# DeltaNet matrices held as diagonal blocks, with the inverse built from 32x32 products on four tiles

### Which function is being tuned?

```python
def gated_delta_direction(q, k, v, g, beta):
    b, h, s, d = q.shape
    c = GDN_CHUNK
    nc = s // c
    q, k, v = (t.reshape(b, h, nc, c, d) for t in (q, k, v))
    g = g.reshape(b, h, nc, c)
    beta = beta.reshape(b, h, nc, c)
    gc = jnp.cumsum(g, axis=-1)
    idx = jnp.arange(c)
    incl = idx[:, None] >= idx[None, :]
    strict = idx[:, None] > idx[None, :]
    gdiff = gc[..., :, None] - gc[..., None, :]
    decay = jnp.where(incl, jnp.exp(jnp.where(incl, gdiff, 0.0)), 0.0)
    k_beta = k * beta[..., None]
    lmat = jnp.where(strict, jnp.einsum('bhnid,bhnjd->bhnij', k_beta, k) * decay, 0.0)
    rhs = jnp.concatenate([v * beta[..., None], k_beta * jnp.exp(gc)[..., None]], axis=-1)
    sol = lax.linalg.triangular_solve(lmat + jnp.eye(c, dtype=F32), rhs, left_side=True, lower=True)
    u_val, w_dec = sol[..., :d], sol[..., d:]
    attn = jnp.einsum('bhnid,bhnjd->bhnij', q, k) * decay
    q_dec = q * jnp.exp(gc)[..., None]
    g_last = gc[..., -1]
    k_state = k * jnp.exp(g_last[..., None] - gc)[..., None]

    def step(state, inp):
        q_n, u_n, w_n, a_n, ks_n, gl_n = inp
        v_new = u_n - jnp.einsum('bhcd,bhde->bhce', w_n, state)
        o_n = jnp.einsum('bhcd,bhde->bhce', q_n, state) + jnp.einsum('bhij,bhje->bhie', a_n, v_new)
        state = state * jnp.exp(gl_n)[..., None, None] + jnp.einsum('bhcd,bhce->bhde', ks_n, v_new)
        return state, o_n

    to_scan = lambda t: jnp.moveaxis(t, 2, 0)
    xs = (to_scan(q_dec), to_scan(u_val), to_scan(w_dec), to_scan(attn), to_scan(k_state), to_scan(g_last))
    _, o = lax.scan(step, jnp.zeros((b, h, d, d), F32), xs)
    return jnp.moveaxis(o, 0, 2).reshape(b, h, s, d)
```

### Which lines change?

A unit now takes 64 columns instead of 128: each half of the partitions holds its own chunk's 64x64 matrix. The rows of cumulated gates and of write strengths are made by GpSimd as a masked 128x1024 operand each, and one matmul of 512 columns per direction sums it; before, each unit had a product of its own. The decay is clamped by a mask before the exponential, so the mask after it goes. Score products and the products with the inverse become twice as many products of 64x64. The inverse is built up to blocks of 32 by products of 32x32, four of them on the four diagonal 32x32 tiles of the array (levels 1 to 4), and the last level joins two blocks of 32 by one pair of such products. Levels 1 to 4 work on two groups (the directions) in place of four.

```diff
@@ -196,13 +214,15 @@
...
-        units = lambda m: m.rearrange("p (u k) -> p u k", k=P)
-        decay, lT, inv, invT = (units(m[:, :]) for m in (m1, m2, m3, m4))
-        low = units(xn[:, :, :].rearrange("p t k -> p (t k)"))
-        prod = units(rpb)
+        units = lambda m: m.rearrange("p (u k) -> p u k", k=CHUNK)
+        blocks_of = lambda m: m.rearrange("p (u k) -> p u k", k=BLK)
+        decay, decay_beta, lT, invT_chunk = units(m1[:, 0:1024]), units(m1[:, 1024:2048]), units(m2[:, 0:1024]), units(m4[:, 1024:2048])
+        gsum, bsum = units(xnT[:, 4:8, :].rearrange("p c t -> p (c t)")), units(xn[:, 1, :])
+        l_blk, inv, invT, prod = blocks_of(m2[:, 1024:1536]), blocks_of(m3[:, 0:512]), blocks_of(m1[:, 1024:1536]), blocks_of(rpb[:, 0:512])
+        low = [blocks_of(xn[:, t, 0:512]) for t in range(2)]
...
-        wT = m2[:, 0:1024].rearrange("p (d t f k) -> p d t f k", d=2, t=TT, f=2)
+        wT = m2[:, 0:1024].rearrange("p (a d t f k) -> p a d t f k", a=2, d=2, t=TT, f=2)
...
@@ -463,14 +486,11 @@
...
-                for d in range(2):
-                    for par in range(2):
+                for summed, made in ((gsum, gsum_ready), (bsum, bsum_ready)):
+                    for d in range(2):
+                        pe.wait_ge(made, 2 * (d + 1))
...
-                        for t in range(TT):
-                            for f in range(2):
-                                k = 2 * t + f
-                                mm = pe.matmul(b[:, k * P:(k + 1) * P], g4[:, t, d, 2 * f + par:2 * f + par + 1].to_broadcast([P, P]), tri[:, d, :],
-                                               start=True, stop=True)
+                        mm = pe.matmul(b[:, :], blocks, summed[:, 8 * d:8 * d + 8, :].rearrange("p u k -> p (u k)"), start=True, stop=True)
...
@@ -517,27 +537,19 @@
...
-                for which in (2, 0):
-                    for par in range(2):
-                        b = fill("v")
-                        r0 = par * HD
-                        for t in range(TT):
-                            for f in range(2):
-                                k = 2 * t + f
-                                mm = pe.matmul(b[:, k * P:(k + 1) * P], qkT[r0:r0 + HD, 2 + f, t * P:(t + 1) * P],
-                                               qkT[r0:r0 + HD, which + f, t * P:(t + 1) * P], start=True, stop=True)
-                        end("v", mm)
...
-                b4 = unit_col(BETA)
-                for d in range(2):
-                    for par in range(2):
-                        b = fill("v")
-                        for t in range(TT):
-                            for f in range(2):
-                                k = 2 * t + f
-                                mm = pe.matmul(b[:, k * P:(k + 1) * P], b4[:, t, d, 2 * f + par:2 * f + par + 1].to_broadcast([P, P]), ident,
-                                               start=True, stop=True)
-                        end("v", mm)
+                pair = [fill("v"), fill("v", 1)]
+                for w, which in enumerate((2, 0)):
+                    for t in range(TT):
+                        for f in range(2):
+                            k = 4 * w + 2 * t + f
+                            for h in halves_of:
+                                tokens = slice(t * P + h.start, t * P + h.stop)
+                                for par in range(2):
+                                    r0 = par * HD
+                                    mm = pe.matmul(pair[par][h, k * CHUNK:(k + 1) * CHUNK], qkT[r0:r0 + HD, 2 + f, tokens],
+                                                   qkT[r0:r0 + HD, which + f, tokens], start=True, stop=True)
+                                    if k == 7 and h.start:
+                                        end("v", mm)
...
@@ -554,40 +566,52 @@
...
-                for q in range(4):
-                    pe.wait_ge(inv0_ready, q + 1)
-                    b = fill("a")
-                    for k in range(4):
-                        mm = pe.transpose(b[:, k * P:(k + 1) * P], invT[:, 4 * q + k, :], ident)
-                    end("a", mm, f"inv{q}")
-                    done[f"inv0{q}"] = done[f"inv{q}"]
+                def block_products(r, d, lhsT, rhs, name):
...
+                    b = fill(r)
+                    for k in range(8):
+                        u = 8 * d + k
+                        for q in quarters_of:
+                            mm = pe.matmul(b[q, k * BLK:(k + 1) * BLK], lhsT[q, u, :], eye_blk[q, :] if rhs is None else rhs[q, u, :], start=True, stop=True)
+                    end(r, mm, name)
...
+                for d in range(2):
+                    pe.wait_ge(inv0_ready, d + 1)
+                    block_products("a", d, invT, None, f"inv{d}")
+                    done[f"inv0{d}"] = done[f"inv{d}"]
...
-                for n in range(1, LEVELS):
-                    pe.wait_ge(low_ready, 2 * n)
-                    for q in range(4):
-                        need(f"inv{q}")
-                        b = fill("a")
-                        for k in range(4):
-                            u = 4 * q + k
-                            mm = pe.matmul(b[:, k * P:(k + 1) * P], low[:, u, :], inv[:, u, :], start=True, stop=True)
-                        end("a", mm, f"prod{q}")
-                        if q == 3:
-                            filled[f"low_used{n}"] = filled["prod3"]
-                    for q in range(4):
-                        need(f"prod{q}")
+                for n in range(1, LEVELS - 1):
+                    for d in range(2):
+                        pe.wait_ge(low_ready, 2 * (n - 1) + d + 1)
+                        need(f"inv{d}")
+                        block_products("a", d, low[n % 2], inv, f"prod{d}")
+                    filled[f"low_used{n}"] = filled["prod1"]
+                    for d in range(2):
+                        need(f"prod{d}")
...
-                            need(f"invT{q}")
-                        if n < LEVELS - 1:
-                            b = fill("v")
-                            for k in range(4):
-                                u = 4 * q + k
-                                mm = pe.matmul(b[:, k * P:(k + 1) * P], invT[:, u, :], prod[:, u, :], start=True, stop=True)
-                            end("v", mm, f"inv{q}")
-                        b = fill("v")
-                        for k in range(4):
-                            u = 4 * q + k
-                            mm = pe.matmul(b[:, k * P:(k + 1) * P], prod[:, u, :], invT[:, u, :], start=True, stop=True)
-                        end("v", mm, f"invT{q}")
+                            need(f"invT{d}")
+                        block_products("v", d, invT, prod, f"inv{d}")
+                        block_products("v", d, prod, invT, f"invT{d}")
...
+                need("inv1")
+                other = lambda d: slice((1 - d) * BLK, (2 - d) * BLK)
+                b = fill("a")
+                for k in range(8):
+                    for hf in range(2):
+                        for d in range(2):
+                            src, dst = quarters_of[2 * hf + d], quarters_of[2 * hf + 1 - d]
+                            mm = pe.matmul(b[dst, k * BLK:(k + 1) * BLK], lT[src, 8 * d + k, other(d)], inv[src, 8 * d + k, :], start=True, stop=True)
+                end("a", mm, "joined")
+                need("joined")
+                need("invT1")
+                b = fill("a")
+                for k in range(8):
+                    for hf in range(2):
+                        for d in range(2):
+                            src, dst = quarters_of[2 * hf + d], quarters_of[2 * hf + 1 - d]
+                            mm = pe.matmul(b[src, k * BLK:(k + 1) * BLK], prod[dst, k, :], invT_chunk[dst, 8 * d + k, other(d)], start=True, stop=True)
+                end("a", mm, "inverse")
...
@@ -598,22 +622,25 @@
...
-                need("invT3")
+                need("inverse")
...
-                        u = 8 * d + k
-                        mm = pe.matmul(b[:, k * HD:(k + 1) * HD], invT[:, u, :], vbeta[:, u, :], start=True, stop=True)
+                        for h in halves_of:
+                            mm = pe.matmul(b[h, k * HD:(k + 1) * HD], invT_chunk[h, 8 * d + k, :], vbeta[h, 8 * d + k, :], start=True, stop=True)
...
+                pair = [fill("a"), fill("a", 1)]
...
-                    b = fill("a")
-                    for par in range(2):
-                        for t in range(TT):
-                            for f in range(2):
+                    for t in range(TT):
+                        for f in range(2):
+                            k = 4 * d + 2 * t + f
+                            for par in range(2):
...
-                                mm = pe.matmul(b[par * HD:(par + 1) * HD, (2 * t + f) * P:(2 * t + f + 1) * P], kdec[:, u, :], invT[:, u, :],
-                                               start=True, stop=True)
-                    end("a", mm, "wT")
```

(168 more changed lines are left out.)

### What did one profiled run look like?

The page is one execution under the profiler, slowest core; times in us unless marked ns, Lnnn a source line. Parts: engine busy times, 40 slices in busy tenths (PEclk is TensorE's granted clock), DMA queues, the critical chain, the costliest instruction groups (busy, mean ns, idle before and its releaser), DMA issues. The chain is left out here.

```text
span 1777.3 us, 19017 instructions
## 1 busy us (share of the span) xinstructions
PE 1394.3 (78%) x7768; PEld 832.2 (47%) x7768; DVE 398.5 (22%) x915; ACT 237.4 (13%) x449; POOL 75.7 (4%) x47
## 2 busy tenths in 40 slices
PE   6999989887756775777589999899866766675764
PEld 5578964745313331333174789547533313331331
DVE  1356540212110111011013546312121100110011
ACT  1221211110100110011102312102101100110011
POOL 0002400000000000000000024000000000000000
PEclk9999989997878878888889999999978888888887
DMA  8921105352999999999966210154449999999995
GB/s 226 307 101 48 48 1 191 143 207 103 423 421 422 422 422 422 422 422 422 377 163 225 95 64 32 46 192 178 154 180 421 421 422 422 422 422 422 422 422 216
DMA packets 120239, 483.86 MB, mean 272 GB/s; under 512 B 36592, under 2 KB 36720, under 8 KB 70640
## 3 DMA queue, kind: packets, MB, share of 16 engines
q1 hardware_dynamic: 120176, 483.00, 68.4%
HBM read 481.94 MB, written 1.05 MB: 272 GB/s over the span
## 5 line engine op out<-in xcount | busy, mean ns | idle before, releaser
L756 PE MATMUL bank<-ring,m 128*32 128x512 f32 x2048 | 265.7, 673 | 117.4 <-DMA ring<-in_w_up 117.4
L773 PE MATMUL bank<-ring,m 128*32 128x512 f32 x1024 | 176.5, 852 | 112.9 <-DMA ring<-in_w_down 112.9
L756 PEld LDWEIGHTS bank<-ring,m 128*32 128x32 f32 x2048 | 74.3, 122 | 296.2 <-issue 296.2
L742 PE MATMUL bank<-m,xn 128*128 128x128 f32 x512 | 126.4, 426 | 43.4 <-DVE m L1190 43.4
L773 PEld LDWEIGHTS bank<-ring,m 128*32 128x32 f32 x1024 | 46.8, 149 | 230.6 <-issue 230.6
L742 PEld LDWEIGHTS bank<-m,xn 128*128 128x128 f32 x512 | 123.4, 335 | 55.3 <-DVE m L1190 55.3
L355 PE MATMUL bank<-xnT,ring 128*128 128x256 f32 x576 | 131.1, 391 | 5.2 <-DVE xnT L839 2.8
L355 PEld LDWEIGHTS bank<-xnT,ring 128*128 128x128 f32 x576 | 112.9, 197 | 23.9 <-DMA ring<-in_w_in 2.8
L1202 DVE TENSOR_TENSOR x<-x,bank 128x512 f32<-128x512 f32 x64 | 44.0, 687 | 333.3 <-PE bank L784 333.3
L364 PE MATMUL bank<-ring 128*128 128x512 f32 x256 | 113.4, 603 | 0.0
L1197 DVE TENSOR_TENSOR m<-m,bank 128x512 f32<-128x512 f32 x16 | 11.0, 688 | 376.0 <-PE bank L756 376.0
(11 more groups left out here) (283 smaller groups left out, 1251.7 us busy)
## 6 DMA issues: line engine op xcount, KB each, us to landing
ring<-in_w_up SPq DMA_DIRECT2D x64, 2048.0 KB, 29.5
ring<-in_w_gate SPq DMA_DIRECT2D x64, 2048.0 KB, 26.0
ring<-in_w_down SPq DMA_DIRECT2D x64, 2048.0 KB, 23.6
ring<-in_w_in SPq DMA_DIRECT2D x12, 2048.0 KB, 15.6
ring<-in_mem_w_k SPq DMA_DIRECT2D x4, 2048.0 KB, 9.1
ring<-in_mem_w_v SPq DMA_DIRECT2D x4, 2048.0 KB, 7.8
ring<-in_w_out SPq DMA_DIRECT2D x4, 2048.0 KB, 7.9
ring<-in_mem_w_q SPq DMA_DIRECT2D x4, 2048.0 KB, 7.7
```

The costliest lines, as they stand in the source:

```text
L742: mm = pe.matmul(bank[g][:, q * P:(q + 1) * P], xn_by_row[:, t, 4 * g + q, :], sel[:, t, :], start=t == 0, stop=t == TT - 1)
L756: mm = pe.matmul(bank[3 + part][e * SLOTS:(e + 1) * SLOTS, :], xg[:, ch, e * SLOTS:(e + 1) * SLOTS], w[e // 2][:, e % 2, q * DE:(q + 1) * ...
L773: mm = pe.matmul(bank[6 + n][e * SLOTS:(e + 1) * SLOTS, :], hidT[:, c4, e * SLOTS:(e + 1) * SLOTS], w[e // 2][:, e % 2, at:at + 512], star ...
```

### How fast was the old version?

| what | value |
|---|---|
| median of 3 runs | 1777.08 us (1774.06 to 1779.08) |
| the profiled execution's own time | 1779.06 us |
| its span in the profile | 1777.3 us |
| TensorE busy (matmul / weight load) | 1394.3 us (78%) / 832.2 us (47%) |
| VectorE, ScalarE, GpSimd busy | 398.5, 237.4, 75.7 us |
| mean granted clock of TensorE | 0.882 |
| VectorE, the subtraction of 512 columns (L1031) x72 | 49.5 us, mean 688 ns |
| GpSimd, the mask of a level (L1427) x20 | 47.0 us, mean 2370 ns |
| DMA in the experts' stage, slices of 20 to 38 | 421 to 423 GB/s |

### What did the forecast say?

TensorE was taken to set the pace where the change acts. Savings of 16 us (inverse), 5 (gate and strength rows) and 3 (scores, products with the inverse) make 24 us per layer, 48 in all: 1730 us, range 1695 to 1766 us.

### Faster or slower?

Change in run time: -0.36%.

The kernel after takes 1772.17 us (1767.23 to 1775.57, 11 runs) beside 1777.3 us before on the same chips: ratio 0.9964, 95% interval 0.9952 to 0.9977. It is faster by 0.36%, 5 us, where 47 us were forecast.

A forecast was written before the change was run, and what follows sets the result against it.

The forecast's parts named there:

- The direction and the bound before: In the inverse before, TensorE is busy throughout; mixer time saved comes off the end, twice; faster by over 0.3%: 0.87.
- The price of a small product: In the inverse after, 1792 records at 17.5 ns each, the pace of 64x64 products on alternating tiles, give 31 us.
- The chain of the two groups: In the inverse, two groups cover chains less well than four, and the joining has small copies: 5 us added.
- The halved clock: Rival in the inverse: non-overlapping tiles or half clock make records 35 ns, 63 us plus 5; kernel 1793 us; slower: 0.09.
- The 8 us saved elsewhere: Per layer outside building the inverse: gate and strength rows save 5 us, scores and products with the inverse another 3 us.

### Why was the prediction wrong?

The main cause of the small gain: TensorE's instruction supply. In the inverse of the kernel after, TensorE's instructions arrive in blocks of 256 (128 matmul and 128 weight-load records), one about every 3.7 us, and it stands still in between: 22.4 us of the 48.2 us of a layer's inverse. Two units were then served by one product of twice the columns, with the left matrix of the first for both, which no longer builds the inverse: 768 of a layer's 1792 matmul records fall away while copies, subtractions and columns stay, and the kernel took 1728.02 us in place of 1772.17. With a product of a single column put ahead of each product, 1664 matmul records more per layer, it took 1861.61 us.

**The direction and the bound before: right.** The claim was that TensorE sets the pace in the inverse before and that time saved in the mixer comes off the end, twice. The two runs with fewer instructions bear it out: with two units per product 22.6 us went from the first layer's inverse and 44 us from the kernel, with eight units per product 27.9 and 57.

**The price of a small product: the step that failed.** The forecast priced a product by the array alone and had no term for the supply of instructions. It took the inverse's 1792 records at 17.5 ns, the pace of 16 records of 64x64 products in a state step, as 31 us, with 5 us for the chain: 52 to 36 us. Measured, the inverse went from 50.0 us (180.77 to 230.80) to 48.2 in the first layer, and from 50.0 to 49.8 in the second (1054.02 to 1103.84 after). These stretches leave out the transposes ahead of the last key projection, which the forecast counts in: with them the first layer went from 51.8 to 49.5 us. So the 52 us before were right, though for 480 records where there are 464, as a transpose leaves one record and not two. The two ends of the inverse before:

```profile
180.77 3.73 PE L572 MATMUL bank<-m,xn 128*128 128x128 f32 x32
...
230.80 1.04 PE L598 MATMUL bank<-const,ring 128*128 128x128 f32 x8
```

The array was quicker than forecast: the first 128 records after the change start within 1.22 us, 9.5 ns each, at full clock, and 236 go by from 180.15 us before the first pause. But the sustained pace is 3.55 us / 128 = 27.7 ns at the best and 28.7 on average, and 16 records are too short a burst to show that. The count of instructions had to be priced by itself: 92 matmul records and 91 loads in 10 us before, 18 instructions per microsecond, against the 72 (256 / 3.55) that were supplied after, where the forecast's 17.5 ns per record, with a load for each, wanted 114.

The Trainium skill, page "Runtime: NRT & Kernel Launch", section "Instruction fetch mechanics", states that instructions come in 16 KiB blocks of 256, and that crossing a block is mostly hidden. The trace agrees with the first (0.20 MB in 12 transfers). The second holds for the kernel before, where TensorE is busy without a gap, and not for this one, where it stands still for 1.6 us or more at nearly every block.

**The chain of the two groups: 5 us allowed, and off the path.** TensorE waited 1.2 us for ScalarE in the inverse after. With one product for eight units the chain became visible, 3.7 us of waiting for VectorE at the join, and the inverse took 20.3 us.

**The halved clock: it came, and did not set the time of the inverse.** The forecast named a price of 35 ns per record, by tiles that don't overlap or by half the clock, as the way to a slower kernel. The price came most of the way, 27.7 ns, but with TensorE idle between blocks, which neither reason gives: the blocks are 3.40 us apart at a clock of 1.00 (two units per product, with twice the columns) and 3.55 at the least at 0.50, and within a block the records on the four tiles still start 13.3 ns apart at 0.50 (60 in 0.80 us). That 32 columns per product at full clock would have kept the same pace is likely from this, and was not isolated. The clock fell in the first pause: TensorE's last record before it ends at 182.51 us, and the clock is 0.50 from 184.2 us to the end of the inverse. It cost something behind the inverse: eight transpose records took 1.97 us in place of 1.04.

**The 8 us saved elsewhere: the savings came, and less than a third stayed.** In the first layer the gate and strength rows took 3.5 us of TensorE in place of 8.3, and the scores 1.0 in place of 2.8, together 6.6. But the products taken away had covered a VectorE chain that ends in the retention's gating. TensorE, done earlier, waited for it, and the clock fell to 0.50 (162 to 166 us), so that the key projection behind it took 9.38 us in place of 7.07. The rows of the kernel after, then those of the kernel before:

```profile
161.54 1.12 PE L564 MATMUL bank<-const,m 128*128 128x128 f32 x4 [3.57 <-DVE m L1025]
162.45 9.38 PE L378 MATMUL bank<-ring 128*128 128x256 f32 x32
```

```profile
163.70 1.08 PE L545 MATMUL bank<-m,ring 64*64 64x256 f32 x8 [0.99 <-DVE m L1001]
164.72 0.66 PE L552 MATMUL bank<-const,m 128*128 128x128 f32 x4
165.21 7.07 PE L355 MATMUL bank<-ring 128*128 128x256 f32 x32
```

Before, the waits in this stretch were three short ones for VectorE's score and strength products, 1.3 us in all. Of the 6.6 us, 2.3 went to the longer wait and 2.8 to the clock, so 1.5 us stayed. What else the first layer kept: 0.3 us of the transposes ahead of the inverse and the second key projection, 1.8 of the inverse, and 1.1 of the products with the inverse. These went from 6.4 to 3.9 us, with 0.9 lost to the transposes at half clock and 0.5 to a longer wait for the last copy. Against that, the kernel after was 1.1 us late ahead of the whole change (127.36 in place of 126.22 at the products of the cumulated gates), which was not traced to a cause.

The first layer's state steps begin 3.6 us earlier in all (235.20 in place of 238.77):

```profile
235.20 0.49 PE L673 MATMUL bank<-small,ring 64*64 64x64 f32 x16 [1.19 <-ACT m L1391]
```

The second layer's begin 9.0 us earlier (1111.49 in place of 1120.49), of which 5.7 were there before its gates (1002.27 in place of 1007.94), so that layer gained 3.3. The two gains add up to the span's 6.9 us; between and behind them the rest of the kernel moved by 2.1 us one way and then the other, and no run shows why.

### What carries over to other kernels?

Price a change that splits products into small ones twice, by the array and by the number of instructions, and take the slower of the two; a burst of 16 records told nothing of the 1664 in a row here. Idle time marked "issue", at even distances that don't fit the program's groups, and one transfer of the instruction queue per pause point to supply: then fewer, wider instructions help. Both runs that had them gave up the right result; how to keep it with fewer products was not tried. Before products are taken away, look at what they covered: the wait that comes next, and the clock after it.

### What was not expected of the hardware?

- TensorE's stream ran at one block of 256 instructions per 3.40 to 3.43 us at full clock (two units per product) and per 3.55 to 3.97 us at half (the kernel after), 13.3 to 15.5 ns per instruction.
- The first pause was the longest, 4.94 us. In the windows the DMA share is 0.98 and 1.04 from 182 to 186 us, when a 2 MB weight load runs; with two units per product the pause beside that load was 3.87 us and the later ones 1.4. That the load delays the block is likely from this, and was not isolated.
- Records of 32x32 products on four tiles started 8.7 ns apart at full clock (62 in the 0.54 us from 181.37 us). The Trainium skill, page "TensorE: Matmul & The Clock Gate", section "Wait — 56ns, not 53.3ns?", states that start to start never drops below about 25 ns; for products on alternating tiles this trace shows otherwise.
- The block's 16 KB move in almost no time. In windows of 0.1 us of the kernel after, a block's first records start at 191.00 us, the transfer lies whole in the window from 192.1 us (164 GB/s), and the next block starts at 194.70. With two units per product at full clock it is 195.00, 196.1 and 198.40. Over the blocks of both kernels behind the first pause the transfer comes 1.0 to 1.2 us after a block's first records, and the next block 2.2 to 2.7 us after the transfer, at either clock. Before the change the transfers are 15 us apart (200.1, 215.6 and 230.7 us) and no pause follows. So what a block costs is waiting around its transfer and not bandwidth (the experts' weights reach 422 GB/s); what that wait consists of, no run here shows.
